# Loading, rounding and multiplying the first part of block 0 in two steps, with the warming products tied to its arrival

## What was changed

The first part of `x` and of `wK` is loaded in two pieces of one tile each, on semaphores of their own for the first piece. ScalarE rounds the four pieces one by one, VectorE subtracts them one by one, and TensorE runs the 6 products of tile 0 as soon as that tile is ready and the 6 of tile 1 after it. In place of 30 warming products in a row there are 14, then 3 once the first tile of `x` is rounded, then 2 once the first tile of `wK` is rounded. The counts that later waits look for go up by one. The four semaphores of the later weight stream (`raw_in`) become the first four of `weights_in`, to make room for the new ones.

```diff
-        kvw_in = [sem(f"kvw_in{i}") for i in range(2 * PARTS)]
+        weights_in = [sem(f"weights_in{i}") for i in range(2 * PARTS)]
+        first_x_in, first_w_in = sem("first_x_in"), sem("first_w_in")
...
-        raw_in = [sem(f"raw_in{i}") for i in range(RAW_SLOTS)]
+        raw_in = weights_in[0:RAW_SLOTS]
...
-                for p in range(PARTS):
+                sp.dma_start(xraw[:, 0, 0:1], io["xp"][0, :, 0:1]).then_inc(first_x_in, 16)
+                sp.dma_start(kv_raw[0][:, 0:1], io["wK"][:, 0:1]).then_inc(first_w_in, 16)
+                sp.dma_start(xraw[:, 0, 1:KP], io["xp"][0, :, 1:KP]).then_inc(x_in[0], 16)
+                sp.dma_start(kv_raw[0][:, 1:KP], io["wK"][:, 1:KP]).then_inc(weights_in[0], 16)
+                for p in range(1, PARTS):
                     load_x(0, p)
                     load_kvw(p)
...
                 pe.wait_ge(zeroed, 1)
-                keep_warm(30, bank[7])
-                for p in range(PARTS):
+                keep_warm(14, bank[7])
+                pe.wait_ge(x_hi, 1)
+                keep_warm(3, bank[7])
+                pe.wait_ge(weights_hi, 1)
+                keep_warm(2, bank[7])
+                for k in range(KP):
+                    pe.wait_ge(x_split, k + 1)
+                    pe.wait_ge(kvw_dve, k + 1)
+                    for t in range(2):
+                        tok = slice(t * P, t * P + P)
+                        pe.matmul(bank[t][:], xh[:, 0, k, tok], kvh[0][:, k], start=(k == 0), stop=False)
+                        pe.matmul(bank[t][:], xh[:, 0, k, tok], kvl[0][:, k], start=False, stop=False)
+                        pe.matmul(bank[t][:], xl[:, 0, k, tok], kvh[0][:, k], start=False, stop=False)
+                for p in range(1, PARTS):
                     for t in range(2):
                         keys(0, t, (p,))
...
-                for p in range(PARTS):
+                act.wait_ge(first_x_in, 16)
+                copy(xh[:, 0, 0:1], xraw[:, 0, 0:1]).then_inc(x_hi, 1)
+                act.wait_ge(first_w_in, 16)
+                copy(kvh[0][:, 0:1], kv_raw[0][:, 0:1]).then_inc(weights_hi, 1)
+                act.wait_ge(x_in[0], 16)
+                copy(xh[:, 0, 1:KP], xraw[:, 0, 1:KP]).then_inc(x_hi, 1)
+                act.wait_ge(weights_in[0], 16)
+                copy(kvh[0][:, 1:KP], kv_raw[0][:, 1:KP]).then_inc(weights_hi, 1)
+                for p in range(1, PARTS):
                     round_x(0, p)
                     round_kvw(p)
...
+                def split_first(i, k):
+
+                    dve.wait_ge(x_hi, i + 1)
+                    nc.vector.tensor_tensor(xl[:, 0, k], xraw[:, 0, k], xh[:, 0, k].bitcast(F32), ALU.subtract).then_inc(x_split, 1)
                     dve.wait_ge(weights_hi, i + 1)
-                    nc.vector.tensor_tensor(kvl[half][:, ks_], kv_raw[half][:, ks_], kvh[half][:, ks_].bitcast(F32), ALU.subtract).then_inc(kvw_dve, 1)
-
-                for p in range(PARTS):
+                    nc.vector.tensor_tensor(kvl[0][:, k], kv_raw[0][:, k], kvh[0][:, k].bitcast(F32), ALU.subtract).then_inc(kvw_dve, 1)
+
+                split_first(0, slice(0, 1))
+                split_first(1, slice(1, KP))
+                for p in range(1, PARTS):
                     split_x(0, p)
                     split_kvw(p)
```

More of the change, by code:

```diff
@@ L365, in load_kvw @@
                     ks_ = slice(i % PARTS * KP, i % PARTS * KP + KP)
-                    sp.dma_start(kv_raw[i // PARTS][:, ks_], io["wV" if i // PARTS else "wK"][:, ks_]).then_inc(kvw_in[i], 16)
+                    sp.dma_start(kv_raw[i // PARTS][:, ks_], io["wV" if i // PARTS else "wK"][:, ks_]).then_inc(weights_in[i], 16)
                 def load_slab(s):
@@ L493, in _ @@
                 half, ks_ = POOL_PART // PARTS, slice(POOL_PART % PARTS * KP, POOL_PART % PARTS * KP + KP)
-                pool.wait_ge(weights_hi, POOL_PART + 1)
+                pool.wait_ge(weights_hi, POOL_PART + 2)
                 nc.gpsimd.tensor_tensor(kvl[half][:, ks_], kv_raw[half][:, ks_], kvh[half][:, ks_].bitcast(F32),
@@ L506, in _ @@
                 pool.wait_ge(gw_in, 16)
-                pool.wait_ge(weights_hi, 2 * PARTS + 1)
+                pool.wait_ge(weights_hi, 2 * PARTS + 2)
                 nc.gpsimd.tensor_tensor(gw[:, :, 32:40], graw[:], gw[:, :, 0:8].bitcast(F32), ALU.subtract).then_inc(gw_ready, 1)
@@ L577, in part_ready @@
                 def part_ready(n, half, p):
-                    pe.wait_ge(x_split, PARTS * n + p + 1)
+                    pe.wait_ge(x_split, PARTS * n + p + 2)
                     i = half * PARTS + p
@@ L583, in part_ready @@
                     elif n == 0:
-                        pe.wait_ge(kvw_dve, dve_parts.index(i) + 1)
+                        pe.wait_ge(kvw_dve, dve_parts.index(i) + 2)
                 def keys(n, t, parts=range(PARTS)):
@@ L955, in round_kvw @@
                     half, ks_ = i // PARTS, slice(i % PARTS * KP, i % PARTS * KP + KP)
-                    act.wait_ge(kvw_in[i], 16)
+                    act.wait_ge(weights_in[i], 16)
                     copy(kvh[half][:, ks_], kv_raw[half][:, ks_]).then_inc(weights_hi, 1)
@@ L962, in round_slab @@
                     _, _, lo, hi = STREAM[s]
-                    act.wait_ge(raw_in[s % RAW_SLOTS], 16 * (s // RAW_SLOTS + 1))
+                    act.wait_ge(raw_in[s % RAW_SLOTS], 16 * (s // RAW_SLOTS + 2))
                     if s >= HI_SLOTS:
@@ L1218, in split_x @@
                     ks_ = slice(p * KP, p * KP + KP)
-                    dve.wait_ge(x_hi, PARTS * n + p + 1)
+                    dve.wait_ge(x_hi, PARTS * n + p + 2)
                     nc.vector.tensor_tensor(xl[:, n % 2, ks_], xraw[:, n % 2, ks_], xh[:, n % 2, ks_].bitcast(F32), ALU.subtract).then_inc(x_split, 1)
@@ L1406, in split_kvw @@
                     half, ks_ = i // PARTS, slice(i % PARTS * KP, i % PARTS * KP + KP)
+                    dve.wait_ge(weights_hi, i + 2)
+                    nc.vector.tensor_tensor(kvl[half][:, ks_], kv_raw[half][:, ks_], kvh[half][:, ks_].bitcast(F32), ALU.subtract).then_inc(kvw_dve, 1)
+                def split_first(i, k):
+                    dve.wait_ge(x_hi, i + 1)
+                    nc.vector.tensor_tensor(xl[:, 0, k], xraw[:, 0, k], xh[:, 0, k].bitcast(F32), ALU.subtract).then_inc(x_split, 1)
                     dve.wait_ge(weights_hi, i + 1)
-                    nc.vector.tensor_tensor(kvl[half][:, ks_], kv_raw[half][:, ks_], kvh[half][:, ks_].bitcast(F32), ALU.subtract).then_inc(kvw_dve, 1)
-                for p in range(PARTS):
+                    nc.vector.tensor_tensor(kvl[0][:, k], kv_raw[0][:, k], kvh[0][:, k].bitcast(F32), ALU.subtract).then_inc(kvw_dve, 1)
+                split_first(0, slice(0, 1))
+                split_first(1, slice(1, KP))
+                for p in range(1, PARTS):
                     split_x(0, p)
```

## The computation

```python
def token_mixers(x, ml_state, swa_fn, w_in, b_ig, b_fg, ml_g, sinks, rel_bias):
    mq, mk, mv, mo, mi, mf, sq, sk, sv = split_in_proj(x @ w_in)
    q, k, v = heads(mq), heads(mk) * (ML_DK ** -0.5), heads(mv)
    ...
    h, C, n, m = mlstm_chunkwise(q, k, v, i_pre, f_pre, *ml_state)
    ...
x = layer_norm(ALPHA * x + mix @ w_out, ln1_g, ln1_b)
x = layer_norm(ALPHA * x + (silu(gate) * up) @ w_ffn_out, ln2_g, ln2_b)
```

## Where the time went without the edit

| | |
|---|---|
| median of 3 runs | 565.27 us (564.11 to 568.88) |
| profiled execution, its own time | 565.83 us |
| its span, slowest core (core 3) | 564.0 us |
| spans of the 8 cores | 554.0 to 564.0 us |
| mean granted clock of the cores | 0.972 to 0.981 |
| PE busy | 528.5 us (94%) |
| PEld busy | 493.0 us (87%) |
| DVE, ACT, POOL busy | 246.2, 197.4, 255.6 us |
| HBM read, written | 63.88 MB, 3.44 MB |

### One profiled run, no edit

One profiled execution on the slowest core, in us unless ns is written; L12 is line 12 of the kernel. 1 busy time (PEld: TensorE's weight loads), 2 busy tenths in 40 slices (PEclk: granted clock), 3 DMA queues, 4 the chain that ended last, 5 costly groups with the idle time before them and its releaser, 6 DMA issues.

```text
span 564.0 us, 9455 instructions; the slowest of 8 cores (554.0 to 564.0 us)
## 1 busy us (share of the span) xinstructions
PE 528.5 (94%) x3848; PEld 493.0 (87%) x3848; DVE 246.2 (44%) x483; ACT 197.4 (35%) x331; POOL 255.6 (45%) x350
## 2 busy tenths in 40 slices
PE   8899999899999999889999969999799999999991
PEld 7798898798998999778888959899799999999990
DVE  2622310422112832756157687363334454445545
ACT  3611120222013021454345553442344444533423
POOL 0200000000002471237532998776667887787764
PEclk9999999999999999999999986999899999999996
DMA  7950245404010330642211530457554555566522
GB/s 179 285 196 1 74 56 77 130 1 158 33 38 1 84 143 1 179 150 77 98 63 53 182 113 0 171 180 146 176 186 170 178 185 182 170 180 194 157 83 76
DMA packets 27922, 67.79 MB, mean 120 GB/s; under 512 B 4588, under 2 KB 11208, under 8 KB 27752
## 3 DMA queue, kind: packets, MB, share of 16 engines
q1 hardware_dynamic: 27880, 67.20, 39.9%
HBM read 63.88 MB, written 3.44 MB: 119 GB/s over the span
## 4 chain that ended last, share of the span: by engine, by line
PE 75%; DMA 11%; DVE 5%; POOL 4%; ACT 2%; SPq 1%; issue 1%; ACTq 0%; DVEq 0%
PE bank L629 14%; PE bank L631 14%; PE bank L630 14%; PE bank L610 4%; PE bank L612 4%; PE bank L611 4%; DMA xraw<-in_xp 4%; PE bank L594 4%; PE bank L596 4%; PE bank L595 4%; POOL wlo L480 3%; PE bank L667 2%; DMA wkraw<-in_wK 2%; DMA raw<-in_wF 2%; DMA raw<-in_w 1%; DMA raw<-in_wO 1%
## 5 line engine op out<-in xcount | busy, mean ns | idle before, releaser
L480 POOL TENSOR_TENSOR wlo<-raw,whi 128x256 fp32r<-128x256 f32 (+1 forms) x296 | 224.6, 789 | 266.7 <-ACT whi L947 266.5
L947 ACT ACTIVATE whi<-raw 128x1024 fp32r<-128x1024 f32 (+1 forms) x90 | 93.7, 1043 | 135.2 <-DMA raw<-in_wF 66.3
L629 PE MATMUL bank<-x1h,whi 128*128 128x260 f32 x352 | 101.1, 287 | 5.9 <-ACT silu L1194 5.0
L630 PE MATMUL bank<-x1l,whi 128*128 128x260 f32 x352 | 100.3, 285 | 0.0
L631 PE MATMUL bank<-x1h,wlo 128*128 128x260 f32 x352 | 100.1, 284 | 0.0
L629 PEld LDWEIGHTS bank<-x1h,whi 128*128 128x128 f32 x352 | 67.4, 191 | 7.4 <-ACT silu L1194 6.1
L1387 DVE TENSOR_TENSOR wlo<-raw,whi 128x384 fp32r<-128x384 f32 (+1 forms) x64 | 49.7, 780 | 51.8 <-ACT whi L947 51.6
L630 PEld LDWEIGHTS bank<-x1l,whi 128*128 128x128 f32 x352 | 67.3, 191 | 0.0
L631 PEld LDWEIGHTS bank<-x1h,wlo 128*128 128x128 f32 x352 | 67.1, 191 | 0.0
L612 PE MATMUL bank<-wvh,xl 128*128 128x256 f32 x224 | 63.4, 283 | 0.0
L610 PE MATMUL bank<-wvh,xh 128*128 128x256 f32 x224 | 63.3, 283 | 0.0
(11 more groups left out here) (320 smaller groups left out, 1016.5 us busy)
## 6 DMA issues: line engine op xcount, KB each, us to landing
raw<-in_wF SPq DMA_DIRECT2D x44, 512.0 KB, 3.6
raw<-in_w SPq DMA_DIRECT2D x16, 512.0 KB, 3.8
xraw<-in_xp SPq DMA_DIRECT2D x28, 256.0 KB, 4.4
raw<-in_wA SPq DMA_DIRECT2D x14, 512.0 KB, 4.0
raw<-in_wO SPq DMA_DIRECT2D x8, 512.0 KB, 3.6
raw<-in_w SPq DMA_DIRECT2D x8, 384.0 KB, 3.2
wvraw<-in_wV SPq DMA_DIRECT2D x4, 520.0 KB, 13.0
wkraw<-in_wK SPq DMA_DIRECT2D x4, 512.0 KB, 10.7
```

What stands on the lines that cost most here:

```text
L480: ins = nc.gpsimd.tensor_tensor(wlo[:, s % RAW_SLOTS, part], raw[:, s % RAW_SLOTS, part], whi[:, s % HI_SLOTS, part].bitcast(F32), ALU.sub ...
L629: pe.matmul(out, a_hi, xhi[:, k], start=first, stop=False)
L630: pe.matmul(out, a_hi, xlo[:, k], start=False, stop=False)
L947: copy = lambda dst, src, scale=1.0: nc.scalar.activation(dst, src, ACT.Copy, scale=scale)
```

## A guess before measuring

The prediction took the kernel as bound by TensorE, and its first 19 us on the slowest core by operand loads. Its terms, -1.50 + 1.50 + about 0.3 us, meant no change: 565.4 us, between 562.5 and 568.5 us.

## Measured

The edit hardly moved the run time (+0.45%).

The changed kernel took 568.37 us (median of 20 runs), beside 565.25 us for the kernel before in 20 runs on the same chip. The ratio is 1.0045, with a 95% interval of 1.0026 to 1.0064: slower by about 2.5 us. Some executions of every kernel, the one before too, are some per cent longer at a lower granted clock on part of the cores: the ratios leave them out, and the one trace of such an execution is that of the kernel with small pads (its cores 4 and 5).

The account below looks back on a forecast made before the run.

Parts of the forecast that it names:

- the slowest core is bound by the loads in the first 19 us, so that starting the first part earlier only lengthens a later wait: Block 0, slowest core: the 1.50 us saved before the first part returns as a longer wait before the second or third.
- some 2 us: Start of block 0: how much earlier the change was said to start the first products.
- other cores may gain up to 1 us: Block 0: cores whose warming products end after their operands are ready may gain about 1 us, but aren't the slowest.
- 0 to 0.5 us for the two added loads: Load queue ahead of wK's third part: two added loads cost 0 to 0.5 us, the DMA engines being full.
- The rival, a clock that falls back: Block 0's 24 key products after 18.62 us at slow pace: 5.5 us more, kernel 571 us; over 1% slower given 5%.
- -1.50 + 1.50 + about 0.3 us, that is no change: Slowest core, block 0: 1.50 us saved at first part, 1.50 us longer later wait, about 0.3 us more.

Follow-up runs that it names:

- the kernel with small pads: The changed kernel with 11 products of 4 by 4 outputs added in block 0's pauses, restoring 3848 matmuls; ratio to the kernel before 1.0011 (0.9990 to 1.0032).

## Review

### Why the forecast of no change held within 1%, and what its sum left out

**The main cause.** That the time barely changed comes from the loads: the first products of block 0, the first block of 256 prompt tokens, started 2.9 us earlier on the mean of the cores, and TensorE then waited longer for the later parts of the same loads, so that its idle time up to 24 us rose by 2.5 us. The loss of 0.45% (interval 0.26 to 0.64%) that is left came with the new warming products: with the 30 old ones back in the changed kernel the ratio was 1.0003 (0.9984 to 1.0023). The part of it that could be traced is that TensorE's program is 22 matmul records shorter, a warming product having two, which makes a slab, a load of 512 KB of weights, come late nearly 500 us behind the edit. In all five traces of kernels with 3826 records, 4 to 7 of 8 cores pause 0.3 to 2.1 us between 500 and 515 us for the low parts of that slab; in all five with 3848 none does. The 200 matmul records around it took 24.25 us on every core of the kernel before. In the changed kernel they took 1.24 us more on the mean of the cores in one trace and 0.70 us more in another, out of a loss of 2.5 and 1.9 us. With nothing changed but the 30 warming products replaced by 19 wider ones of the same total columns they took 0.79 us more, and the kernel 1.0028 times the time before (1.0006 to 1.0049). With 11 tiny products added to the changed kernel, which restore the length, they took 24.25 us again on cores 0 to 3, 6 and 7, and the ratio was 1.0011 (0.9990 to 1.0032), beside 1.0045 and 1.0034 for the changed kernel in two calls.

**How the length delays a slab is read from the traces.** A load of 16 KB on the instruction queue begins 377 to 383 matmul records before the last in the kernel before, and 347 to 371 in the five traces with 3826 records. The slab that is then under way the longest lands 3.5 to 4.0 us after its issue in the kernel before, 4.2 to 6.5 us in the first trace of the changed kernel, 4.2 to 5.2 us with the wider products and 3.6 to 4.0 us with the tiny ones. On three cores of other kernels with 3848 records the load happened to lie at 367 to 370, and the slab took 4.8 to 5.1 us there. The Trainium skill, page "Runtime: NRT & Kernel Launch", section "Instruction fetch mechanics", says that instructions are fetched in blocks of 16 KiB, 256 instructions, over a DMA queue of the sequencer's own. The trace agrees: 30 loads of 16 KB for 3848 matmuls and as many weight loads, 7696 / 256 = 30.1, an estimate that leaves other instructions out. The Trainium skill, page "DMA: Bandwidth & Descriptors", section "Queues, rings and completion order", says that a DMA engine finishes a packet of one queue before it turns to another; no run here shows the order of packets inside an engine. No kernel moved an instruction load on purpose without changing the number of instructions.

**What that does not cover.** The rest of the loss, some 1.3 and 1.2 us in the two traces of the changed kernel if the mean core stands for the slowest, was not located, and by the ratios the length alone could have cost 0.3 to 2.8 us. The mean of the 8 cores' spans, over the same executions, sets the kernels apart less than the slowest core does: beside the kernel before it is 1.2 us longer for the changed kernel in its second call, 0.5 us with the wider products, 0.9 us with the tiny ones and 1.0 us with the old warming back, each with an interval of 0.6 to 0.9 us to either side. By it neither the loss from the shorter program nor its return is resolved. One kernel also stands against the length as a rule: with 13 further warming products in block 0's pauses, 3852 matmul records, the ratio was 1.0036, with the pause on one core and the 200 records 0.27 us longer than before.

**The step "the slowest core is bound by the loads in the first 19 us, so that starting the first part earlier only lengthens a later wait" was right.** The first key product came 2.9 us earlier on the mean (10.53 to 7.63 us; "some 2 us" had been said), TensorE's idle time up to 24 us rose from 1.33 to 3.81 us, and the values of the block began no earlier to speak of, at 24.42 us and in a second trace at 23.07, against 23.18.

**The step "other cores may gain up to 1 us" was not borne out.** The earliest start of the values on any core was 21.73 us before, and 22.19 and 22.11 us in the two traces after.

**The term "0 to 0.5 us for the two added loads" stays open.** The fourth part of the key weights was rounded 0.71 us later in one trace and 0.06 us later in the other. With the loads whole again and the rest of the change kept the ratio was 1.0029, so no cost of the split shows.

**The rival, a clock that falls back, was right as a mechanism and not as a price.** It had 571 us if all 24 key products after 18.62 us ran slowly. (The 14 and 35 "warming products" of its first 8 us are matmul records, two to a product; the pace does double, from 0.21 to 0.11 us a record.) The granted clock did fall to 0.50 in or behind such pauses, on five cores in one trace and on one core in the other. The first trace did start its next block 1.25 us later than before on the mean. Yet the kernel with the tiny products lost clock on five cores, began its next block 1.22 us later, and took 1.0011 times the time (0.9990 to 1.0032). When pauses were filled so that no core lost clock, the ratio was still 1.0036.

**The step that failed is the sum itself, "-1.50 + 1.50 + about 0.3 us, that is no change".** Its terms all lay in the first 24 us, as if 11 warming products fewer at the start could act nowhere else. The term left out is the length of the engine's program, which the kernel that changed it alone puts at 1.6 us (0.3 to 2.8) and the stretch around the late slab at 0.7 to 1.2 us. The time stayed inside the range of 562.5 to 568.5 us, near its upper end: that is owed to the width of the range, about 3 us to either side, and not to the sum.

### What to carry to other kernels

When an edit changes the number of instructions of a long unrolled engine program, compare the whole span and not only the place of the edit: here a load of the instruction queue moved against tight data loads nearly 500 us later. To see such a thing, compare the time between the same two products in every trace, counted from the end: in the stretch that took 24.25 us on all cores before, a loss of 0.2 us on one core stands out, which the time of the kernel hides. For an effect of less than half a per cent, take a second trace of the same kernel before building on what the first shows, and make one kernel that changes only the count and one that restores it. A shorter wait for the first operands was worth nothing here, where a later part of the same load stream sets the end.

### What the runs showed of the hardware that was not expected

- Eleven warming products fewer, at equal columns and with no added wait, came with 0.28% (0.06 to 0.49%) more time in a kernel of 565 us, and with pauses of up to 0.88 us nearly 500 us behind them.
- A load of 16 KB on the instruction queue, one packet of 0.9 to 1.9 us, went with a weight slab of 512 KB landing in 4.2 to 5.2 us where it took 3.5 to 4.0 us, depending on where in the stream it fell.
- Warming products of 80 columns kept TensorE busy from 1.00 to about 14 us and never sped up, 60 matmul records in 13.09 us, while 60 records of 128 columns took 8.62 us in the kernel before, speeding up on the way.
- The granted clock fell on core 0 of the changed kernel after a pause of 4.56 us, on core 5 after one of 2.23 us, and not on core 3 after one of 2.74 us.
